# The attention output of the memory block, computed with tokens in the output rows and turned by transposes

## The diff under test

The two products trade their operands. Before, 128 columns of the values were loaded as weights and all 128 columns of `m_pT` moved, so that features came out in the partitions, for every pair of heads; `memory_out` then picked the columns of the right head. Now the probabilities of one head are loaded as weights (64 columns for a prompt head, 32 for the decoding ones), the head's 256 value columns move, and tokens come out in the partitions: two prompt heads in the two halves, four decoding heads in the four quarters. ScalarE copies the three results to `om_tok`, TensorE turns them by six 128 x 128 transposes, and the high and low parts are then read from there. ScalarE's split of unit `mo` 2 and its issue of the `mem_v` store come after those copies, VectorE's split of `mo` 2 after the low parts of the output.

```diff
-             XL_S: (..., (("om_full", 2), ("mem_stored", 32))),
+             XL_S: (..., (("om_full", 3), ("mem_stored", 32))),
...
+    def memory_out(i, dst):
+
+        if i < 2:
+            return (bank(6 - i)[:, 0:2 * P].rearrange("p (j b t) -> p j b t", j=2, b=2),
+                    dst[:, 4 * i:4 * i + 4, 0:OWN].rearrange("p (b j) t -> p j b t", b=2))
+        return (bank(7)[:, 0:2 * P].rearrange("p (j h t) -> p j h t", j=2, h=MH)[:, :, :, 32 - DT:32],
+                dst[:, :, OWN:T].rearrange("p (h j) t -> p j h t", h=MH))
...
         mv_out(3, (1,))
-        high_until(UNIT["mo", 2])
+        for i in range(3):
+            e.wait_ge(S("om_full"), i + 1)
+            src = bank(5)[:, 0:MD] if i == 1 else bank(4)[:, 128 * i:128 * i + MD]
+            e.activation(om_tok[:, i, :], src, ACT.Copy).then_inc(S("om_tok"), 1)
         e.wait_ge(S("mv_out"), 8)
         e.dma_start(O["mem_v"], mv_tok[0:MEM_OWN, 0, :]).then_inc(S("mem_stored"), 16)
-        for a in range(2):
-            if a:
-                high_until(UNIT["mo", 3])
-            e.wait_ge(S("om_full"), a + 1)
-            for b in range(2):
-                for src, dst in memory_out(a, b, om_hi):
-                    e.activation(dst, src, ACT.Copy).then_inc(S("om_hi"), 1)
+        for n, i in enumerate((0, 2, 1)):
+            e.wait_ge(S("omT_full"), n + 1)
+            src, dst = memory_out(i, om_hi)
+            e.activation(dst, src, ACT.Copy).then_inc(S("om_hi"), 1)
+        high_until(UNIT["mo", 3])
...
-        for i in range(3):
+        for i in range(2):
             low("mo", i)
...
+        for n, i in enumerate((0, 2, 1)):
+            e.wait_ge(S("om_hi"), n + 1)
+            (src, hi), (_, lo) = memory_out(i, om_hi), memory_out(i, om_lo)
+            sub(lo, src, hi.bitcast(F32)).then_inc(S("om_lo"), 1)
+        low("mo", 2)
         low("mo", 3)
...
-        for a in range(2):
-            e.wait_ge(S("mv_out"), 7 + a)
-            for k in range(4 * a, 4 * a + 4):
-                out = slice((k % 4) * P, (k % 4 + 1) * P)
-                for t in range(2):
-                    mm(bank(4 + a)[:, out], mv_tok[:, t, k * P:(k + 1) * P], m_pT[:, k // 4, t, :], start=t == 0, stop=t == 1)
-                for t in range(2):
-                    ins = mm(bank(6 + a)[:, out], mv_s[:, t, k * P:(k + 1) * P], m_pT[:, 2, t, :], start=t == 0, stop=t == 1)
+        def memory_product(i):
+
+            for t in range(2):
+                for b in range(2):
+                    h = 2 * i + b
+                    ins = mm(bank(4)[64 * b:64 * b + 64, MD * i:MD * (i + 1)], m_pT[:, i, t, 64 * b:64 * b + 64], mv_tok[:, t, MD * h:MD * (h + 1)],
+                             start=t == 0, stop=t == 1)
             ins.then_inc(S("om_full"), 1)
-        e.wait_ge(S("om_lo"), 8)
+
+        def turn_memory(i):
+
+            for j in range(2):
+                out = bank((6, 5, 7)[i])[:, j * P:(j + 1) * P]
+                ins = e.transpose(out, om_tok[:, (0, 2, 1)[i], j * P:(j + 1) * P], ident[:])
+            ins.then_inc(S("omT_full"), 1)
+
+        e.wait_ge(S("mv_out"), 7)
+        memory_product(0)
+        for t in range(2):
+            for h in range(MH):
+                ins = mm(bank(5)[32 * h:32 * h + 32, 0:MD], m_pT[:, 2, t, 32 * h:32 * h + 32], mv_s[:, t, MD * h:MD * (h + 1)], start=t == 0, stop=t == 1)
+        ins.then_inc(S("om_full"), 1)
+        e.wait_ge(S("mv_out"), 8)
+        e.wait_ge(S("om_tok"), 1)
+        memory_product(1)
+        for n, i in enumerate((0, 2, 1)):
+            e.wait_ge(S("om_tok"), n + 1)
+            turn_memory(i)
+        e.wait_ge(S("om_lo"), 3)
         dense("mo", 0, om_hi, om_lo)
```

More of the change, by code:

```diff
@@ L194, in build @@
     mkT_s = at("mkT_s", [P, KT, NMEM], F32, TMP)
+    om_tok = at("om_tok", [P, 3, MD], F32, TMP)
     mv_s = at("mv_s", [P, 2, D], F32, DK)
@@ L295, in build @@
              MEM2_S: (UNIT["mv", 3] + 0.2, FFN, len(UNITS), (("mv_full", 8),)),
-             XL_S: (UNIT["mv", 3] + 0.3, FFN, len(UNITS), (("om_full", 2), ("mem_stored", 32))),
-             XL2_S: (UNIT["mv", 3] + 0.4, FFN, len(UNITS), (("om_full", 2), ("mem_stored", 32)))}
+             XL_S: (UNIT["mv", 3] + 0.3, FFN, len(UNITS), (("om_full", 3), ("mem_stored", 32))),
+             XL2_S: (UNIT["mv", 3] + 0.4, FFN, len(UNITS), (("om_full", 3), ("mem_stored", 32)))}
     def open_to(n, r):
@@ L1673, in _ @@
         e.wait_ge(S("mpT_out"), 2)
-        for a in range(2):
-            e.wait_ge(S("mv_out"), 7 + a)
-            for k in range(4 * a, 4 * a + 4):
-                out = slice((k % 4) * P, (k % 4 + 1) * P)
-                for t in range(2):
-                    mm(bank(4 + a)[:, out], mv_tok[:, t, k * P:(k + 1) * P], m_pT[:, k // 4, t, :], start=t == 0, stop=t == 1)
-                for t in range(2):
-                    ins = mm(bank(6 + a)[:, out], mv_s[:, t, k * P:(k + 1) * P], m_pT[:, 2, t, :], start=t == 0, stop=t == 1)
-            ins.then_inc(S("om_full"), 1)
-        e.wait_ge(S("om_lo"), 8)
+        def memory_product(i):
[4 more added lines that the diff above has]
+                             start=t == 0, stop=t == 1)
+            ins.then_inc(S("om_full"), 1)
+        def turn_memory(i):
[16 more added lines that the diff above has]
+        e.wait_ge(S("om_lo"), 3)
         dense("mo", 0, om_hi, om_lo)
```

## The computation

```python
N_MEM, N_MEM_HEADS, MEM_HEAD_DIM, D_MODEL = 256, 4, 256, 1024
def mem_attend(hn, mk, mv, w_mq, w_mo):
    q = (hn @ w_mq).reshape(b, t, N_MEM_HEADS, MEM_HEAD_DIM)
    s = jnp.einsum("bqhd,bkhd->bhqk", q, mk.astype(q.dtype), preferred_element_type=jnp.float32)
    p = jax.nn.softmax(s * (MEM_HEAD_DIM ** -0.5), axis=-1)
    o = jnp.einsum("bhqk,bkhd->bqhd", p.astype(q.dtype), mv.astype(q.dtype)).reshape(b, t, D_MODEL)
    return o @ w_mo
```

## The kernel as it stood

| what | value |
| --- | --- |
| time, median of 3 runs | 353.21 us |
| the profiled execution's own time | 353.77 us |
| its span, slowest core (6) | 351.9 us |
| spans of the 8 cores | 347.2 to 351.9 us |
| granted TensorE clock, per core | 0.990 to 0.996 of full speed |
| TensorE busy | 326.5 us, 93% of the span |
| VectorE busy | 261.7 us, 74% |
| ScalarE busy | 209.7 us, 60% |
| chain that ended last, by engine | TensorE 76%, VectorE 11%, ScalarE 6% |
| store of `mem_v`, from issue to landing | 8.0 us |

### Profiler output for the unedited kernel

The page is one execution under the profiler, slowest core; times in us unless marked ns, Lnnn a source line. Parts: engine busy times, 40 slices in busy tenths (PEclk is TensorE's granted clock), DMA queues, the critical chain, the costliest instruction groups (busy, mean ns, idle before and its releaser), DMA issues.

```text
span 351.9 us, 7347 instructions; the slowest of 8 cores (347.2 to 351.9 us)
## 1 busy us (share of the span) xinstructions
PE 326.5 (93%) x3137; PEld 299.6 (85%) x3137; DVE 261.7 (74%) x441; ACT 209.7 (60%) x292; POOL 9.2 (3%) x11
## 2 busy tenths in 40 slices
PE   1999999989999999999999988989999999999991
PEld 1999999968999889978999977989978888888860
DVE  0759999968697679971579784665998888888733
ACT  1789250747643855365677835774976666666451
POOL 4000000050000000000000000000000000000000
PEclk9999999999999999999999999999999999999997
DMA  6999302372030943889287997399999999997001
GB/s 171 307 256 370 122 13 109 129 251 103 2 121 0 215 176 115 259 258 302 86 251 289 316 326 228 106 311 331 328 333 348 339 354 324 346 345 259 0 0 32
DMA packets 14152, 75.05 MB, mean 213 GB/s; under 512 B 3500, under 2 KB 3884, under 8 KB 5928
## 3 DMA queue, kind: packets, MB, share of 16 engines
q1 hardware_dynamic: 11232, 71.38, 61.4%
q10 hardware_dynamic: 2568, 2.16, 2.2%
q0 software_dynamic: 320, 1.05, 0.9%
HBM read 73.73 MB, written 0.85 MB: 212 GB/s over the span
## 4 chain that ended last, share of the span: by engine, by line
PE 76%; DVE 11%; ACT 6%; issue 2%; DMA 2%; another core or an unknown queue 2%; DVEq 0%; ACTq 0%
PE pall L1317 15%; PE pall L1319 14%; PE pall L1318 14%; PE pall L1332 13%; DVE ring_lo L340 5%; PE pall L1347 3%; DMA first<-in_first 2%; PE pall L1386 2%; ACT w_hi L437 2%; PE pall L1364 1%; PE pall L1559 1%; PE pall L1594 1%; DVE y_tok L1212 1%; PE pall L1681 1%
## 5 line engine op out<-in xcount | busy, mean ns | idle before, releaser
L340 DVE TENSOR_TENSOR ring_lo<-ring,w_hi 128x2048 fp32r<-128x2048 f32 x59 | 134.0, 2285 | 25.6 <-ACT w_hi L437 25.2
L437 ACT ACTIVATE w_hi<-ring 128x2048 fp32r<-128x2048 f32 x59 | 110.7, 1908 | 6.3 <-PE pall L1332 3.3
L1317 PE MATMUL pall<-w_hi,x_hi 128*68 128x256 f32 (+2 forms) x304 | 85.9, 283 | 1.6 <-DVE ring_lo L340 1.6
L1319 PE MATMUL pall<-w_hi,x_lo 128*68 128x256 f32 (+2 forms) x304 | 85.3, 281 | 0.0
L1318 PE MATMUL pall<-ring_lo,x_hi 128*68 128x256 f32 (+2 forms) x304 | 85.1, 280 | 0.0
L1317 PEld LDWEIGHTS pall<-w_hi,x_hi 128*68 128x68 f32 (+2 forms) x304 | 44.5, 146 | 4.3 <-DVE ring_lo L340 2.1
L1318 PEld LDWEIGHTS pall<-ring_lo,x_hi 128*68 128x68 f32 (+2 forms) x304 | 44.3, 146 | 1.5
L1319 PEld LDWEIGHTS pall<-w_hi,x_lo 128*68 128x68 f32 (+2 forms) x304 | 44.3, 146 | 0.8 <-issue 0.2
L770 ACT ACTIVATE sil<-pall,small 68x256 f32<-68x256 f32 x11 | 5.2, 470 | 26.2 <-PE pall L1319 26.2
L1332 PE MATMUL pall<-x_hi,w_hi 128*128 128x256 f32 x96 | 19.4, 284 | 0.0
L1332 PE MATMUL pall<-x_hi,ring_lo 128*128 128x256 f32 x96 | 19.2, 282 | 0.0
(11 more groups left out here) (323 smaller groups left out, 646.8 us busy)
## 6 DMA issues: line engine op xcount, KB each, us to landing
ring<-in_w_units SPq DMA_DIRECT2D x61, 1024.0 KB, 10.1
xn<-in_x_win ACTq DMA_DIRECT2D x2, 516.0 KB, 9.5
xn<-in_x_win SPq DMA_DIRECT2D x2, 516.0 KB, 12.2
m_raw<-in_mem_win SPq DMA_DIRECT2D x1, 1024.0 KB, 24.9
mkT_s<-in_mem_k_cache SPq DMA_DIRECT2D x1, 1024.0 KB, 7.2
mv_s<-in_mem_v_cache SPq DMA_DIRECT2D x1, 1024.0 KB, 10.5
consts<-in_consts SPq DMA_DIRECT2D x1, 640.0 KB, 17.1
ring<-in_w_first ACTq DMA_DIRECT2D x2, 256.0 KB, 10.7
```

What stands on the lines that cost most here:

```text
L340: e.tensor_tensor(ring_lo[r][:], ring[r][:], high(n)[:].bitcast(F32), ALU.subtract).then_inc(S("w_lo"), 1)
L437: e.activation(high(u)[:], ring[place[u]][:], ACT.Copy).then_inc(S("w_hi_ready"), 1)
L1317: mm(out, x_h, wh[:, cols], start=first, stop=False)
L1319: return mm(out, x_l, wh[:, cols], start=False, stop=last)
```

## A guess before measuring

It took TensorE to bound the stretch from the memory output products to `mo` 0. `mo` 0 starts 3.2 us earlier, 0.2 may be given back: 353.2 - 3.0 = 350.2 us, range 349.3 to 351.7.

## Timing with the edit

The edit saved 1.0% of the run time.

The changed kernel takes 350.36 us (median of 5 runs), the kernel before 354.02 us in the same session (5 runs); the ratio is 0.990, with a 95% interval of 0.9875 to 0.9926, or about 3.5 us saved. The medians are over all runs, while the ratio and the single times of the experiments leave out executions in which the cores of a die ran at a lower clock.

What follows compares the result with a forecast made beforehand.

Steps and rivals of the forecast that it cites:

- the tail behind the products: Between last product and `mo` 0: copy about 0.7 us, two transposes 0.3, high and low parts 1.3; `mo` 0 at about 228.5.
- what is given back: In the output projection: later weight splits, from `mo` 2 on, and the norm behind fit barely, which may cost 0.2 us.
- TensorE bounds the stretch, and time saved there reaches the end: From memory output products to `mo` 0, 8.65 us; TensorE is busy 94.4 of 96.0 us in the feed-forward part behind.
- The three products take 3.05 us, by the price of the score products: Memory output products: 2.0 + 1.05 us, as same-shaped score products took, in place of 7.15, ending near 226.15.
- The late store of `mem_v` may delay weights, which TensorE doesn't wait for: The `mem_v` store goes out 3 us later and can delay weight loads behind it; TensorE did not wait for weights.
- The way to the other side: Memory output products in halves and quarters don't overlap: 7.1 us, longer tail remains, about 354.2 us; chance of slower 0.05.

## Review

### Why the prediction was right

The forecast was 350.2 us, 3.0 us less, and 350.36 us was measured, 3.5 us less by the ratio. The direction and the mechanism held; two terms of the sum, the tail behind the products and what is given back, were both set too dear. That the time came out within 0.2 us is luck in part: the kernel before took 354.02 us in the comparison where the forecast started from 353.2, and the larger saving made up for it.

The main cause is that products which write different halves or quarters of the partitions run at the same time. After the change 32 records of TensorE with 256 moving columns each take 3.03 us, against 7.15 us for the 64 records before; with the same number and shapes of instructions, but all products writing the same partitions, they take 7.31 us, the stretch from the first product to the first unit of the output projection (`mo` 0) goes from 5.0 to 9.2 us, and the kernel takes 353.7 us. Without that overlap the change would have been a loss in this stretch, 9.2 us against 8.65 before, and no gain in the whole.

- *TensorE bounds the stretch, and time saved there reaches the end.* Right. The stretch went from 8.65 us down to 4.96 on all 8 cores, and from there to the end the slowest core needs 119.6 us, against 120.2 before on the core that was slowest then and 119.6 on the same one.
- *The three products take 3.05 us, by the price of the score products.* Right, 3.03 us, though closer than the reading was. The forecast took 2.0 us for 16 score records, which is the length up to the end of the last one; up to the start of the next group they took 1.93 us (213.01 to 214.94). That they ran as one group and the new prompt products are two groups of 8, which took 2.03 us together, made up for the difference. Reading the price from instructions of the same shape and place in the partitions, rather than from the columns they move, was the step that carried the forecast: by columns alone it would have been 7.1 us. The page "TensorEngine Tiling (Array Packing)" of the Trainium skill describes this, under Performance Considerations, as a swap of the stationary and the streaming operand with column tiling where the streamed side is 64 or 32 wide, and its Theoretical Speedup gives up to 2 and up to 4 times. The trace agrees: taking the overlap away made a prompt product 1.8 times as long (1.87 against 1.02 us) and the decoding one 3.6 times (3.57 against 1.00 us).
- *The longer tail puts `mo` 0 5.4 us behind the first product.* Mis-sized: it was 4.96 us on the slowest core. The terms of the tail (a copy 0.7, two transposes 0.3, high and low parts 1.3) were added as if one followed the other, 2.3 us, and rounded up a little on the way; from the end of the products to `mo` 0 it took 1.93 us (227.04 to 228.97), with copies of 0.38 us in place of the 0.47 it reckoned from, and ScalarE making the high parts of the first groups while TensorE still turns the last.
- *0.2 us are given back, as the weight split of unit 2 of the output projection now comes behind the copies.* Mis-sized: nothing was. The splits ended at 239.9 us, and VectorE then stood idle for 0.67 us until ScalarE had the squares it waited for. With nothing but this split put back, ahead of ScalarE's copies and VectorE's low parts, the stretch got 0.77 us longer instead, as the third product waits for ScalarE's copy of the first: the new place of the split is a small part of the gain.
- *The late store of `mem_v` may delay weights, which TensorE doesn't wait for.* Right: in the same 96 us of the feed-forward part TensorE was busy 94.39 us, against 94.42 before.
- *The way to the other side: products in different partitions don't overlap, take 7.1 us, and the time is 354.2 us.* Its condition didn't hold, but its price did: with the overlap taken away, 7.31 us and 353.7 to 354.5 us.

What the change did not gain from is that fewer useless columns move. In the kernel before, cutting the moving columns from 128 to 64 and 32 left 8 records at 0.89 us, and the kernel then lost about 4 us (357.35 us) to a lower granted clock.

### What to carry to other kernels

Where a product has few rows on one side (heads of 64 or 32 tokens), make that side the loaded weights, give the heads different halves or quarters of the output partitions and move the wide side: the 32 records took 3.0 us so, and 7.3 us in one group. The price of a turn afterwards is paid mostly in the shade, if the copy out of each product is given to an engine that is free then; look at what that engine has queued, as one 1.9 us piece of other work ahead of the copies cost 0.77 us here. Cutting moving columns below 128 behind 128 x 128 fp32 weights saved nothing here, and is to be tried with an eye on the granted clock.

### What the runs showed of the hardware

- Products that write different halves or quarters of the partitions overlapped almost fully. Where all wrote one group of partitions, a record of 256 columns starts every 0.216 us: 8 of them are 1.73 us, and the product took 1.87; 16 are 3.46 us, and it took 3.57. Shared by two halves or four quarters, each group of partitions has 4 records, 0.86 us, and the products took 1.02 and 1.00 us. So about 0.11 to 0.16 us per product is left over whatever the number of records. In the changed kernel the weight loads of each later group start only after about 0.4 us without one ("issue"), while before the change the first load of the memory products runs ahead of its product (222.96 against 223.07 us):

```profile
225.03 0.59 PEld L1698 LDWEIGHTS pall<-mv_s,m_pT 128*32 128x32 f32 x16 [0.39 <-issue]
...
226.03 0.63 PEld L1683 LDWEIGHTS pall<-mv_tok,m_pT 128*64 128x64 f32 x8 [0.41 <-issue]
...
227.04 0.75 PEld L1691 LDWEIGHTS pall<-consts,om_tok 128*128 128x128 f32 x6 [0.39 <-issue]
```

  "TensorEngine Tiling (Array Packing)" of the Trainium skill says, in Key Properties, that a change of the tiling mode drains the engine. The gaps stand where the shape changes and so agree with it; that they are the cause of what is left over was not tried.
- The order of the products in the queue did not matter here: with the heads in the outer loop, so that two products in a row write the same partitions, the three groups still took 1.02 us each.
- The granted clock fell from 1.00 to 0.50 during products that followed each other without a gap, once they moved 64 and 32 columns in place of 128; TensorE was busy 2.00 of 2.00 us in the stretch in which it fell, and the clock was back at 1.00 from 240 us on. All 8 cores show such a fall, for 6.8 to 13.7 us; with 128 columns none does at this place, nor does any with the swapped operands. "TensorE: Matmul & The Clock Gate" of the Trainium skill, Part 1, has the clock set by how busy the engine was, and the lower level after idling. Read with busy as the share of time that the profile shows, that rule would have kept the clock up and the kernel at about 353 us; the measured fall and 357.35 us decide. The trace is of one execution, but a second took 357.38 us, its cores with a mean granted clock of 0.975 to 0.979 where those of the kernel before have 0.990 to 0.996. The number of moving columns is all that was altered; how it acts on the clock stays open.
